# A hybrid layer on one core: attention scores issued one step ahead, norm roots before pool differences, setup work moved into the steps

### Which function is being tuned?

```python
def fox_attend(q, cq, qpos, k_all, v_all, c_allT):
    s = jnp.einsum('bqhd,bkhd->bhqk', q, k_all).astype(F32) * (HEAD_DIM ** -0.5)
    s = s + jnp.swapaxes(cq, 1, 2)[..., None] - c_allT[:, :, None, :]
    mask = jnp.arange(k_all.shape[1])[None, :] <= qpos[:, None]
    p = jax.nn.softmax(jnp.where(mask, s, -jnp.inf), axis=-1)
    return jnp.einsum('bhqk,bkhd->bqhd', p.astype(v_all.dtype), v_all)

def layer(x, p, gla_s0, conv_prefix, pool_prefix, fox_past, start):
    z = rms_norm(x, p['norm1_g']) @ p['w_in']      # queries, keys, values, gates of all mixers
    ...
    o_gla = rms_norm(o_gla, gla_norm_g) * silu(g_g)          # gated linear attention, 4 heads of 64
    o_fox = fox_run(fq, fk, fv, log_f, fox_past)             # attention with a forget gate
    o_conv = silu(layer_norm(causal_dwconv(u_ext, ...)))     # depthwise convolution, 31 taps
    o_pool, pool_state = pool_mix(p_u, pool_prefix, start, p['pool_w'], p['pool_scale'])
    mix = jnp.concatenate([o_gla, o_fox, o_conv, o_pool], axis=-1)
    x = x + mix @ p['w_out']
    x = x + hier_moe(rms_norm(x, p['norm2_g']), ...)         # 16 experts, two for each token
```

### Which lines change?

In `fox`, the scores of step n+1 are issued in step n, between the turn of the probabilities and the values; before, they stood at the head of step n+1. Of the eight forget rows only four are made before step 0, the others in steps 4 to 7; ScalarE takes its two silu activations before them. The pages' totals, carries and bias move into steps 0, 1 and 2 on both engines. GpSimd clears the old semaphores after it has made `qbd`.

In `gla_pool_norms`, ScalarE makes the samples' masked values (`vmask`) instead of VectorE, the scaling of the samples' state moves from tile 4 to tile 6, TensorE waits for the state's products to be read instead of for the new state, VectorE takes gates and norm roots ahead of the pool's differences, and TensorE spreads the roots before it makes the pool's products, which get two PSUM banks of their own.

In the routing, 18 comparisons become two, and the gather's indices are written ahead of the gates' one-hot products.

```diff
@@ fox, TensorE
-                for n in range(2 * H):
-                    h = n // 2
-                    if n >= 4:
-                        e.wait_ge(ck_out, n - 3)
-                    e.matmul(ps[:, n % 4, :], m.ident[F4, FROW + h:FROW + h + 1].broadcast_to([H, P]),
-                             m.CF[F4, n % 2 * 512:n % 2 * 512 + 512], start=True, stop=True).then_inc(ck_mm, 1)
-
-                e.wait_ge(page_sums, 1)
...
-                e.wait_ge(page_sums, 3)
-                e.wait_ge(ck_out, 2 * H)
+                def forget_row(k):
+                    h = k % H
+                    if k > H:
+                        e.wait_ge(ck_out, k)
+                    e.matmul(ps[:, k if k < H else 1, :], m.ident[F4, FROW + h:FROW + h + 1].broadcast_to([H, P]),
+                             m.CF[F4, k // H * 512:k // H * 512 + 512], start=True, stop=True).then_inc(ck_mm, 1)
+
+                for k in range(H):
+                    forget_row(k)
+                e.wait_ge(ck_out, H)
...
+                def scores(n):
+                    i, h = steps[n]
+                    o, c = HD * (h % 2), h // 2
+                    if n >= 1:
+                        e.wait_ge(p_read, n)
+                    for g in range(groups(n)):
+                        w = min(512, (i + 1) * P - 512 * g)
+                        mm = e.matmul(ps[:, g, 0:w], m.Z[o:o + HD, ZFQ + c, i * P:i * P + P],
+                                      m.Z[o:o + HD, ZFK + c, 512 * g:512 * g + w], start=True, stop=True)
+                    mm.then_inc(p_sc, 1)
+
+                scores(0)
                 for n in range(LAST):
-                    if n < N:
-
-                        i, h = steps[n]
-                        o, c = HD * (h % 2), h // 2
-                        if n >= 1:
-                            e.wait_ge(p_read, n)
-                        for g in range(groups(n)):
...
-                        mm.then_inc(p_sc, 1)
                     b = sample_at(n, 4)
                     if b is not None:
                         sample_out(b)
...
+                    if REST_AT <= n < REST_AT + H:
+                        forget_row(H + n - REST_AT)
+                    if n == 1:
+                        page_sums_1()
+                    if n == 2:
+                        page_sums_2()
...
                             mm.then_inc(p_tr, 1)
+                    if n + 1 < N:
+                        scores(n + 1)
                     b = sample_at(n, 2)
                     if b is not None:
                         sample_spread(b)
...
+                        if n == 3:
+                            e.wait_ge(page_sums, 3)
@@ fox, VectorE (the bodies of page_totals, page_carries and page_bias are those that stood before step 0)
+                        if n == 0:
+                            e.wait_ge(ck_out, H)
+                        if n == FAR:
+                            e.wait_ge(ck_out, 2 * H)
                         e.wait_ge(p_sc, n + 1)
...
+                    if n < 3:
+                        (page_totals, page_carries, page_bias)[n]()
@@ gla_pool_norms
+                for b in range(DEC_B):
+                    i = e.activation(vmask[:, b, :], m.V[0:NS, NT - 1, 0:W], ACT.Copy, scale=m.sampmask[:, DEC_L * b + DEC_L - 1:DEC_L * b + DEC_L])
+                i.then_inc(vm_ready, 1)
...
-                    if t == 3:
-                        for b in range(DEC_B):
-                            i = e.tensor_scalar(vmask[:, b, :], m.V[0:NS, NT - 1, 0:W], m.sampmask[:, DEC_L * b + DEC_L - 1:DEC_L * b + DEC_L], None, ALU.mult)
-                        i.then_inc(vm_ready, 1)
-                    if t == 4:
+                    if t == 6:
                         e.wait_ge(st_in, 16 * (H + 1))
...
+                e.wait_ge(silu, 1)
+                e.wait_ge(o_out, NT)
+                for c in range(2):
+                    e.scalar_tensor_tensor(out=QE[:, c], in0=QE[:, c], scalar=m.gla_g[:, c:c + 1], in1=m.Z[:, ZG + c, :], op0=ALU.mult, op1=ALU.mult)
+                e.wait_ge(n_std, 1)
+                e.reciprocal(rec[:, 0:NT - 1, :], std[:, 0:NT - 1, :])
+                e.reciprocal(rec[0:NS, NT - 1, :], std[0:NS, NT - 1, :]).then_inc(n_rec, 1)
                 e.wait_ge(p_d, 1)
...
-                e.wait_ge(ss_out, 1)
+                e.wait_ge(ss_read, 1)
@@ route
-            for k in range(C2):
-                e.tensor_scalar(oh_pos[:, k], m.pos_id[:], pos[:, k:k + 1], None, ALU.is_equal).then_inc(pos_done, 1)
+            for c in range(2):
+                k = slice(c * NT, (c + 1) * NT)
+                e.tensor_tensor(oh_pos[:, k], m.pos_id[:].unsqueeze(1).broadcast_to([P, NT, P]), pos[:, k].unsqueeze(2).broadcast_to([P, NT, P]),
+                                ALU.is_equal).then_inc(pos_done, 1)
...
+            e.wait_ge(table_mm, 1)
+            e.tensor_scalar(m.gidx[:], ps[:, 6, 0:SLOT_TILES], -1.0, 0.0, ALU.add, ALU.max).then_inc(m.gidx_known, 1)
             for c, part in enumerate((gate_hi, gate_lo)):
```

More of the change, by code:

```diff
@@ L800, in gla_pool_norms @@
         a_mm, a_out, o_mm, o_out, kv_mm, kv_read, s_sc = (sem(n) for n in ("a_mm", "a_out", "o_mm", "o_out", "kv_mm", "kv_read", "s_sc"))
-        ss_sc, vm_ready, ss_mm, s_out, ss_out = sem("ss_sc"), sem("vm_ready"), sem("ss_mm"), sem("s_out"), sem("ss_out")
+        ss_sc, vm_ready, ss_mm, s_out, ss_read, ss_out = sem("ss_sc"), sem("vm_ready"), sem("ss_mm"), sem("s_out"), sem("ss_read"), sem("ss_out")
         silu, stored = sem("silu"), sem("stored")
@@ L892, in _ @@
                     e.wait_ge(p_mm, n + 1)
-                    e.activation(m.mixT[:, 6 + c, w0:w1], ps[:, n % 4, 0:w1 - w0], ACT.Copy, scale=m.pscale[:, c:c + 1]).then_inc(p_out, 1)
+                    e.activation(m.mixT[:, 6 + c, w0:w1], ps[:, 6 + n % 2, 0:w1 - w0], ACT.Copy, scale=m.pscale[:, c:c + 1]).then_inc(p_out, 1)
             @block.vector
@@ L968, in _ @@
                     e.tensor_tensor(SS[:, c], SS[:, c], scaled(e_last), ALU.mult)
-                    e.tensor_tensor(KVs[:, c], ps[:, 6 + c, :].rearrange("p (b e) -> p b e", b=DEC_B), scaled(e_dlm), ALU.mult)
+                    i = e.tensor_tensor(KVs[:, c], ps[:, 6 + c, :].rearrange("p (b e) -> p b e", b=DEC_B), scaled(e_dlm), ALU.mult)
+                i.then_inc(ss_read, 1)
                 e.drain()
                 e.tensor_tensor(SS[:], SS[:], KVs, ALU.add).then_inc(ss_out, 1)
+                e.wait_ge(silu, 1)
[5 more added lines that the diff above has]
+                e.reciprocal(rec[0:NS, NT - 1, :], std[0:NS, NT - 1, :]).then_inc(n_rec, 1)
                 e.wait_ge(p_d, 1)
@@ L984, in _ @@
                 i.then_inc(p_diff, 1)
[L985 to L991, removed]
                 e.wait_ge(k_sent, 16 * NT)
@@ L1093, in _ @@
                 e.wait_ge(a_out, NT)
[L1094 to L1100, removed]
-                    if n >= 4:
-                        e.wait_ge(p_out, n - 3)
-                    e.matmul(to, m.poolw[:, c, :], src, start=True, stop=True).then_inc(p_mm, 1)
                 e.wait_ge(n_rec, 1)
                 e.wait_ge(o_out, NT)
-                e.wait_ge(p_out, 6)
                 for n in range(6):
@@ L1114, in _ @@
                     i.then_inc(n_spread, 1)
+                e.wait_ge(p_diff, 1)
+                for n in range(6):
+                    c, k = n // 3, n % 3
+                    src, w = ((pa[:, c, PMAX:PMAX + 512], 512), (pa[:, c, PMAX + 512:], 512), (pxs[:, c, :, PMAX:], NS))[k]
+                    to = ps[:, 6 + n % 2, 0:w]
+                    if k == 2:
+                        to = to.rearrange("p (b l) -> p b l", l=DEC_L)
+                    if n >= 2:
+                        e.wait_ge(p_out, n - 1)
+                    e.matmul(to, m.poolw[:, c, :], src, start=True, stop=True).then_inc(p_mm, 1)
 def fox(nc, m):
@@ L1175, in fox @@
         LAST = N + 5
+        REST_AT, FAR = H, 4 * H
         groups = lambda n: steps[n][0] // 4 + 1
@@ L1232, in _ @@
                 e.drain()
-                for old in m.old_sems:
-                    e.sem_clear(old)
                 for h in range(H):
@@ L1240, in _ @@
                 e.drain().then_inc(qbd_ready, 1)
+                for old in m.old_sems:
+                    e.sem_clear(old)
             @block.scalar
             def _(e):
-                for n in range(2 * H):
-                    e.wait_ge(ck_mm, n + 1)
-                    e.copy(ck[:, n // 2, n % 2 * 512:n % 2 * 512 + 512], ps[:, n % 4, :]).then_inc(ck_out, 1)
+                def forget_row(k):
+                    e.wait_ge(ck_mm, k + 1)
+                    e.copy(ck[:, k % H, k // H * 512:k // H * 512 + 512], ps[:, k if k < H else 1, :]).then_inc(ck_out, 1)
                 for n in range(2):
                     e.activation(m.mixT[:, 4 + n, :], m.Z[:, ZCB + n, :], ACT.Silu, bias=m.ln_b[:, n:n + 1]).then_inc(silu_done, 1)
+                for k in range(H):
+                    forget_row(k)
                 for n in range(LAST):
@@ L1297, in _ @@
```

(102 more changed lines are left out.)

### What did one profiled run look like?

How to read it: one execution, slowest core, us unless ns; L and a number is a source line. 1 busy time by engine, 2 the same in 40 slices (tenths; PEclk the granted TensorE clock), 3 DMA queues, 4 the chain that set the end, 5 groups by cost and what they waited for, 6 DMA issues and landing times. The chain is left out here.

```text
span 1186.6 us, 17657 instructions
## 1 busy us (share of the span) xinstructions
PE 1071.5 (90%) x6043; PEld 863.3 (73%) x6043; DVE 810.8 (68%) x1035; ACT 544.3 (46%) x659; POOL 291.8 (25%) x212
## 2 busy tenths in 40 slices
PE   5999999989787868888869999489999999999995
PEld 4869999979663545555548887378888888888884
DVE  6714799959673545655544334689898898898883
ACT  4314542223323323433442111178787777787782
POOL 4010444210321000000000000024454554544631
PEclk9998999999876688988889999599999999999998
DMA  6300211120212455555274121599989999875643
GB/s 224 65 1 18 54 38 52 36 74 2 73 20 81 142 160 158 155 160 167 60 258 186 74 91 72 192 354 405 386 302 335 387 401 390 276 229 167 194 109 51
DMA packets 96814, 195.84 MB, mean 165 GB/s; under 512 B 18539, under 2 KB 72144, under 8 KB 84444
## 3 DMA queue, kind: packets, MB, share of 16 engines
q1 hardware_dynamic: 88684, 165.96, 40.2%
q0 software_dynamic: 7776, 27.99, 9.1%
q10 hardware_dynamic: 288, 1.05, 0.2%
HBM read 209.12 MB, written 23.89 MB: 196 GB/s over the span
## 5 line engine op out<-in xcount | busy, mean ns | idle before, releaser
L2302 PE MATMUL ps<-low,hgT_hi 128*128 128x512 f32 x352 | 139.1, 395 | 0.0
L185 PE MATMUL ps<-hT_hi,wz_hi 128*128 128x352 f32 x384 | 128.1, 334 | 0.0
L185 PE MATMUL ps<-hT_lo,wz_hi 128*128 128x352 f32 x384 | 125.0, 326 | 0.0
L185 PE MATMUL ps<-hT_hi,wz_lo 128*128 128x352 f32 x384 | 124.9, 325 | 0.0
L2213 DVE TENSOR_TENSOR low<-wg,wg_hi 128x2048 fp32r<-128x2048 f32 x44 | 100.6, 2286 | 10.4 <-PE ps L2303 9.3
L554 DVE SCALAR_TENSOR_TENSOR Z<-Z,tapT 128x512 f32<-128x512 f32 (+29 forms) x79 | 102.0, 1331 | 3.3 <-issue 0.4
L2092 POOL DMA_INDIRECT out_y_rows<-yo,scol x22 | 55.5, 2523 | 190.5 <-ACT yo L2160 172.5
L2223 DVE TENSOR_TENSOR low<-wu,wu_hi 128x2048 fp32r<-128x2048 f32 x44 | 98.8, 2283 | 1.1 <-ACT wu_hi L2132 1.1
L2233 DVE TENSOR_TENSOR low<-wd,wd_hi 128x2048 fp32r<-128x2048 f32 x42 | 95.5, 2285 | 0.8 <-ACT wd_hi L2138 0.4
L1661 POOL DMA_DIRECT2D normed_rows<-h x9 | 4.9, 543 | 363.4 <-DVE h L1724 363.4
L2125 ACT CAST wg_hi<-wg 128x2048 fp32r<-128x2048 f32 x44 | 82.0, 1907 | 11.5 <-DMA wg<-in_exp_w_gate 11.1
(11 more groups left out here) (458 smaller groups left out, 2494.9 us busy)
## 6 DMA issues: line engine op xcount, KB each, us to landing
wg<-in_exp_w_gate SPq DMA_DIRECT2D x44, 1024.0 KB
wu<-in_exp_w_up SPq DMA_DIRECT2D x44, 1024.0 KB
wd<-in_exp_w_down SPq DMA_DIRECT2D x44, 1024.0 KB
kpg<-in_cache_k SPq DMA_DIRECT2D x128, 128.0 KB, 2.1
vpg<-in_cache_v SPq DMA_DIRECT2D x128, 128.0 KB, 2.5
wz<-in_w_in SPq DMA_DIRECT2D x16, 512.0 KB, 4.3
out_y_rows<-x SPq DMA_DIRECT2D x9, 512.0 KB, 2.6
x<-in_x_prompt SPq DMA_DIRECT2D x8, 512.0 KB, 11.5
```

The lines of the kernel that those rows point to most:

```text
L185: i = e.matmul(out, a, b, start=(k == n == 0), stop=(k == len(pairs) - 1 and n == 2))
L2302: e.matmul(ps[:, 2 * b + n, :], rows_hi[:, k, :], low(b, c)[:, k - c * KC // 2, :], start=False, stop=False)
```

### How long did it take before?

| what | before |
|---|---|
| median of three runs | 1191.99 us |
| profiled execution | 1188.56 us, span 1186.6 us |
| PE, DVE, ACT, POOL busy in the whole span | 1071.5, 810.8, 544.3, 291.8 us |
| 338 to 367 us (end of the gla stage), 29 us | PE 25.86, DVE 17.07 us, clock 0.76 |
| 367 to 386 us (setup of attention), 19 us | PE 12.34, DVE 8.14 us, clock 0.50 |
| 440 to 480 us (steps), 40 us | PE 33.62, DVE 20.04 us, clock 0.85 |
| 480 to 520 us (steps), 40 us | PE 32.08, DVE 25.51 us, clock 0.92 |

### Faster or slower?

Run time went down by 2.5%.

The change made the kernel faster: 1161.44 us (median of four runs, 1160.65 to 1163.54) against 1192.38 us for the kernel before in the same series (1187.37 to 1193.23). The ratio is 0.9752, with a 95% interval from 0.9722 to 0.9782. The profiled execution took 1161.12 us with a span of 1158.9 us, 27.7 us less than the span of 1186.6 before; by the medians the difference is 30.9 us.

A forecast was written before the change was run, and what follows sets the result against it. It took the kernel around the change as 32 attention steps in which TensorE and VectorE wait for each other, neither full. Terms 20 + 6 + 1.5 + 1.5 = 29 us, from 1192 to 1163 us, between 1149 and 1178.

The forecast's parts named there:

- Which wait ends the step: Attention steps: VectorE idles 61.2 us for scores issued behind the values; TensorE then waits 14.2 and 11.3 us for late results.
- the steps: The 32 attention steps: issuing the next scores ahead of the values saves 20 us in all.
- the two waits: TensorE's waits in attention for the sample's row maximum (14.2 us) and turned probabilities (11.3 us): some 17 of 25.5 us go.
- The clock: Attention stage, clock granted at 0.83 to 0.93: fewer gaps remove some slow stretches, for about 3 us more.
- The setup: Start of attention: first score read 16 us earlier, 9 to 10 us come back in steps 0 to 2; net 6.
- The gla stage: Stage before attention: loses the 3.2 us wait for masked scores, but pool differences (6.6 us) come later; net 1.5 us.
- The routing: Routing ahead of the experts: the gather's indices, at 763.05 us, come about 1.5 us earlier.
- The other side: Attention: in-order TensorE holds back values, pages' work stalls first steps, cache pages come no sooner; 1198 us; slower 0.03.

### Why was the prediction right?

The main cause of the gain is that TensorE issues the scores of step n+1 ahead of the values of step n. With that order alone, in the kernel before, the time fell by 18.5 us by the medians (1195.46 to 1176.97 us; 16.8 by the spans). With all of the change but that order, the time was 1176.58 us instead of 1161.44, 13 us by the spans. The whole change gave 27.7 us by the spans and 30.9 by the medians.

- **Which wait ends the step.** The prediction said that VectorE idles because its scores are issued behind the values, and that TensorE then waits for what VectorE gives late. That was right in what it says of TensorE: its wait for the sample's maximum fell from 14.2 to 2.6 us, and that for the turned probabilities from 11.3 to 1.8. With the order alone in the kernel before they were 4.4 and 1.1 us, and with the scores alone put back 13.1 and 10.5 again. On VectorE's side the idle time ahead of the score reads fell from 61.2 to 15.9 us as foreseen, but most of it moved: ahead of the read of a sample's output it grew from 12.7 to 48.5 us, of which the prediction says nothing. TensorE lost nothing by it: its wait for VectorE behind that read was 5.6 us before and 2.6 after.
- **Its size.** It put the steps at 20 us: 17 from the two waits and 3 from the clock. The two waits fell by 21.1 us, the steps and their end by 17.4 (14.1 from step 5 to step 31, 3.3 behind it). Most of the difference went to loads: TensorE's waits for cached pages grew from 6.6 to 17.2 us. The sum had no term for that. With the new order alone in the kernel before these waits were 13.4 us, with the new order and all but the setup 8.0, and with all but the order 7.7 over the steps. They are longest where the order and the earlier start are together. That shorter steps ask for their pages sooner fits this, but how much each part adds is open.
- **The clock.** From step 5 to step 31 the granted clock rose from 0.91 to 0.94, and TensorE's busy time fell by 2.4 us; 3 were forecast. The size is right, the reason is not shown. With the scores put back the clock was 0.91, but with the scores alone moved it was 0.90, and with all but the setup 0.88. The three kernels that have both the early scores and the moved setup (the whole change, and two with a part of the gla stage put back) had 0.93 to 0.94. Over whole executions the clock was 0.939 to 0.944 with the whole change, 0.930 to 0.940 with all but the order, 0.925 to 0.936 with the order alone, and 0.923 to 0.932 in the kernel before. Why it needs both parts to rise stayed open. In the Trainium skill, "TensorE: Matmul & The Clock Gate", section "Part 1: The HAM clock gate", the array is said to run at 1.2 GHz when it has been idle and at 2.4 GHz when it has been busy. By that rule the removed idle time should show as a higher granted clock. From step 5 to step 31 the traces of the kernels before and after agree (33.8 us idle at 0.91, 22.1 at 0.94), and two others do not: 23.2 us idle at 0.90 with the order alone, 17.7 at 0.88 with the setup alone put back.
- **The setup.** The forecast was a start 16 us earlier, 9 to 10 of which come back in the first steps. The start came 15.0 us earlier and 10.4 came back by step 5, which leaves 4.6 where the forecast had 6. With the setup alone put back the time was 1167.37 us and the span 5.9 us longer, of which 3.7 stood by step 5 and 2.2 came behind it at a lower clock (0.88 against 0.94). The mechanism holds, and the size is 4 to 5 us.
- **The gla stage** was mis-sized: 1.5 us forecast, 5.4 measured. Only the wait for masked scores (3.2 us) was counted, and half of it was written off because the pool's differences now come later. The later differences cost nothing and gain nothing that can be seen: with the old order of norm roots and differences put back the kernel took 1161.33 us. All of the 5.4 us come from what stands ahead of the mean squares, which started at 337.8 instead of 343.5 us. In the stretch ahead of them TensorE was idle for 4.6 us before (3.2 for masked scores, 1.3 for the new state of the samples) and for 0.1 after; the 1.3 us were in no term of the sum. The eight masked values were 6.1 us of VectorE's work in the middle of a chain of tiles; with them alone put back the stage ended 8.6 us later in the profiled execution (the slowest of four), 3.3 of them as idle time and 5.0 as a lower clock (0.68 against 0.84). The shorter wait for the state and the later scaling were not tried alone.
- **The routing** was put at 1.5 us. From the first output product to the gather's indices it gave 0.9 (147.1 to 146.2 us), and the gather took 0.6 us more from the indices to the first expert product (5.8 to 6.4). The other traces agree: from the first output product to the first expert product it is 152.9 and 153.0 us in the two kernels with the old routing and 152.5 to 152.9 in the five with the new. So the routing is worth at most 0.5 us, and the term was 1 us or more too high: the rows of the gather did not come as much sooner as its indices.
- **The other side.** The prediction's fear was that the fixed order of TensorE would hold the values back behind a score product that waits for VectorE. That wait was 2.8 us in total, 2.5 of it once, in the early step where VectorE makes the bias. In most steps VectorE has read its scores by the time that TensorE has turned the keys and the probabilities: in one step of the middle the reads run from 497.46 to 498.58 us, and the next score products start at 499.62.

The sum was right (29 us forecast, 27.7 by the spans) in part by luck: the steps were put 2.6 us too high, the setup 1.4 and the routing about 1, the gla stage 3.9 too low, and these errors nearly cancel.

### What carries over to other kernels?

In a loop where one engine works in order and another answers it, look for the consumer's idle time ahead of its first read; if the producer does work in between that the consumer does not need, issue the next step's product before that work, and fill the producer's own wait with it. Judge the gain by the producer's waits and not by the consumer's idle time: here most of that only moved to another read, from which the kernel took no harm. Count what the faster loop will ask for next: here the waits for the cache took back part of what the two waits gave. Setup that moves into the first steps is not hidden when those steps are short: about two thirds of a start 15 us earlier came back. The change of order between the norm roots and the pool's differences was worth nothing here: TensorE was busy for 18 of 20.5 us there in either order. And a clock that rises together with a change is not yet an effect of it: with the same order of the scores it was 0.88, 0.90 and 0.94 over the same steps.

### What did the runs show of the hardware that was not expected?

A single wait in a run of small products can cost more than its length. In the kernel with the masked values back on VectorE, TensorE waited 3.3 us, and the products behind it went at the lower clock (0.50 of full speed) from some 329 to 342 us: eight products of 32x512 took 3.68 us instead of 1.93, and the whole stretch 28.1 instead of 19.8 us, of which only 3.3 were idle time. The kernel before has a wait of 2.9 us at the same place. Its clock fell to 0.50 there too, but was back at full speed by 333 us, so that the like stretch shows 0.84 and took 25.1 us. The kernel with nothing but the scores early has the same code in this stage as the kernel before. It waited twice, for 1.9 and 1.7 us, and went at the lower clock from some 334 to 337 us only. Why the clock stayed low for 13 us in one case and for 4 or fewer in the others was not settled; the times of such a stretch are those of one execution.

The clock also fell where TensorE did not wait. In the kernel after the change it is 0.50 from 338 to 344 us, where the engine is recorded busy all the time; ahead of that it made 64 products of 64x4, and in this stretch the mean squares, with two elements in each row. The kernel before shows the same from 344 to 350 us, there behind a wait of 1.3 us.
